# Softmax division on ScalarE, two taps per unit, norm roots through a GpSimd power, 512-column feed-forward products

### Which function is being tuned?

```python
def rms_norm(x, g):
    y = x * lax.rsqrt(jnp.mean(x * x, axis=-1, keepdims=True) + EPS)
    return y * g
...
for layer in range(DEPTH):
    xn = rms_norm(h, mix_norm_g[layer])
    a = xn @ w_in[layer]
    y_conv = conv_branch(a[..., :o1], ...)    # GLU, depthwise conv of 31 taps, layer norm, swish, @ out_w
    y_sgu = sgu_branch(a[..., o1:o2], ...)    # gelu, layer norm, mixing over 128 positions, @ out_w
    y_attn = attn_branch(a[..., o2:o3], ...)  # scores + bias, softmax, @ v, @ out_w (8 heads)
    g = jax.nn.sigmoid(a[..., o3:] + b_gate[layer])
    h = h + (g0 * y_conv + g1 * y_sgu + g2 * y_attn) @ w_out[layer]
    xn = rms_norm(h, ffn_norm_g[layer])
    if layer % 2 == 0:
        h = h + (jax.nn.silu(xn @ wg) * (xn @ wu)) @ wd
    else:
        h = h + moe_swiglu(xn, ...)
return rms_norm(h, final_norm_g)
```

### What does the change do?

The reciprocal of a head's row sums stays on VectorE, and the two multiplications by it go to ScalarE. VectorE's taps are done two per unit from unit 4 to 14, none in 15 to 18, two from unit 19. Four RMS norms get their root from a GpSimd power and one Newton step on VectorE, with the factors folded: GpSimd gives z = (s + D eps)^(-1/2), and VectorE z (48 - 16 (s + D eps) z z). In the dense feed-forward the high part of the weights is multiplied by both parts of the activations in one matmul of 512 columns, whose halves VectorE adds while it empties the bank; the SiLU and the product then read SBUF. Declarations of semaphores are left out here.

```diff
-        x_hi = sb("x_hi", [P, 2048], F32R)
-        x_lo = sb("x_lo", [P, 2048], F32R)
+        x_parts = sb("x_parts", [P, 4096], F32R)
+        x_hi, x_lo = x_parts[:, 0:2048], x_parts[:, 2048:4096]
         br_ab = sb("br_ab", [P, 4096], F32R)
         br_c = sb("br_c", [P, 2048], F32R)
+        xT_both = x_parts[:, :].rearrange("p (s k t) -> p k s t", s=2, k=KD)
         xT_hi = x_hi[:, :].rearrange("p (k t) -> p k t", k=KD)
...
                                    .then_inc(s_exp, 1)
+                        if u == s + 2:
+                            act.wait_ge(s_inverse, heads + hd + 1)
+                            for q, (a, b) in enumerate(((0, 256), (256, 384))):
+                                act.activation(S[:, hd % 2, a:b], S[:, hd % 2, a:b], ACT.Copy,
+                                               scale=small[:, 16 + 2 * (hd % 2) + q:17 + 2 * (hd % 2) + q])\
+                                   .then_inc(p_ready, 1)
                         if u == s + 3:
...
             def ffn_silu(f, turn=None):
-                u = FFN_BASE + (2 + 3 * (f - 1) if f else 0)
-                act.wait_ge(unit_used, at(u + 1, turn, 12))
-                if f >= 2 or turn is not None:
-                    act.wait_ge(a_read[1], at(FFN_A_BASE // 2 + f - 1, turn, 4))
-                act.activation(f_sl[:, f % 2, :], bank[0][:, 0:T], ACT.Silu).then_inc(a_read[0], 1)
+                act.wait_ge(a_read[0], at(FFN_A_BASE // 2 + f + 1, turn, 4))
+                act.activation(f_sl[:, f % 2, :], f_sl[:, f % 2, :], ACT.Silu).then_inc(gate_done, 1)
...
-                act.wait_ge(a_read[1], at(FFN_A_BASE // 2 + f + 1, turn, 4))
+                act.wait_ge(f_mul, at(f + 1, turn, 4))
                 if f >= 2 or turn is not None:
...
+            def shifted_sum(order, n, i):
+
+                dve.wait_ge(sumsq, 2 * n + i + 1)
+                dve.tensor_scalar(root[:, i, 1:2], small[:, i:i + 1], D * EPS, None, ALU.add).then_inc(sum_ready, 1)
+                order.mark(dve.tensor_scalar(root[:, i, 0:1], small[:, i:i + 1], -16.0, -16.0 * D * EPS,
+                                             ALU.mult, ALU.add))
+
+            def refine_root(order, n, i):
+
+                z, t, v = rms[:, i:i + 1], root[:, i, 3:4], root[:, i, 0:1]
+                dve.wait_ge(root_made, 2 * n + i + 1)
+                dve.wait_ge(order.sem, order.value())
+                order.link(dve.tensor_scalar(t, z, z, v, ALU.mult, ALU.mult))
+                order.link(dve.tensor_scalar(z, t, 48.0, z, ALU.add, ALU.mult))
+
             def norm_scale(n, between=None):
-                sums = [small[:, i:i + 1] for i in range(NT)]
-                ready = lambda i: dve.wait_ge(sumsq, 2 * n + i + 1)
-                for i in rsqrt_steps(order, sums, 1.0 / D, ready, apart=between is not None):
+                shifted_sum(order, n, 0)
+                for i in range(NT):
+                    refine_root(order, n, i)
+                    if i == 0 and not between:
+                        shifted_sum(order, n, 1)
                     if n < 3:
...
                         between()
+                        shifted_sum(order, n, 1)
...
                             dve.wait_ge(s_exp, 2 * (heads + hd + 1))
-                            order.link(dve.reciprocal(small[:, 16 + par2:18 + par2], small[:, 12 + par2:14 + par2]))
-                            for q, (a, b) in enumerate(((0, 256), (256, 384))):
-                                dve.tensor_scalar(S[:, two, a:b], S[:, two, a:b],
-                                                  small[:, 16 + par2 + q:17 + par2 + q], None, ALU.mult)\
-                                   .then_inc(p_ready, 1)
+                            dve.reciprocal(small[:, 16 + par2:18 + par2], small[:, 12 + par2:14 + par2])\
+                               .then_inc(s_inverse, 1)
                     split_lo(base + u + AHEAD)
...
                     if u >= 4 and taps_done < 2 * (TAPS + 1):
-                        pace = 3 if u < 13 else 2 if u < 15 else 0 if u < 19 else 1 if u < 25 else 2
+                        pace = 2 if u < 15 else 0 if u < 19 else 2
                         for _ in range(min(pace, 2 * (TAPS + 1) - taps_done)):
...
+            def ffn_sum(b, f, turn=None):
+
+                u = FFN_BASE + (2 + 3 * (f - 1) if f else 0) + b
+                dve.wait_ge(unit_used, at(u + 1, turn, 12))
+                dst = (f_sl, f_h)[b][:, f % 2, :]
+                dve.tensor_reduce(dst, bank[b][:, :].rearrange("p (s t) -> p t s", s=2), AX.X, ALU.add)\
+                   .then_inc(a_read[b], 1)
+
             def ffn_mul(f, turn=None):
-                u = FFN_BASE + (2 + 3 * (f - 1) if f else 0) + 1
-                dve.wait_ge(unit_used, at(u + 1, turn, 12))
-                dve.wait_ge(a_read[0], at(FFN_A_BASE // 2 + f + 1, turn, 4))
-                dve.tensor_tensor(f_h[:, f % 2, :], f_sl[:, f % 2, :], bank[1][:, 0:T], ALU.mult)\
-                   .then_inc(a_read[1], 1)
+                dve.wait_ge(a_read[1], at(FFN_A_BASE // 2 + f + 1, turn, 4))
+                dve.wait_ge(gate_done, at(f + 1, turn, 4))
+                dve.tensor_tensor(f_h[:, f % 2, :], f_sl[:, f % 2, :], f_h[:, f % 2, :], ALU.mult)\
+                   .then_inc(f_mul, 1)
...
                 split_lo(u + AHEAD, turn)
+                ffn_sum(0, f, turn)
                 split_lo(u + 1 + AHEAD, turn)
+                ffn_sum(1, f, turn)
                 ffn_mul(f, turn)
...
             split_lo(FFN_BASE + AHEAD)
+            ffn_sum(0, 0)
             split_lo(FFN_BASE + 1 + AHEAD)
+            ffn_sum(1, 0)
             ffn_mul(0)
...
                     pe.wait_ge(a_read[b], at(FFN_A_BASE // 2 + f, turn, 4))
-                    if f == 0 and b == 0:
-                        ins = first_product(bank[b][:, 0:T], w, 1)
-                    else:
-                        ins = turned(bank[b][:, 0:T], w, 0, [xT_hi, xT_lo], KD)
+                    for k in range(KD):
+                        if f == 0 and b == 0:
+                            pe.wait_ge(xt_lo, KD + k + 1)
+                        pe.matmul(bank[b][:, 0:2 * T], w[0][:, k, :], xT_both[:, k, :, :], start=k == 0, stop=False)
+                        ins = pe.matmul(bank[b][:, 0:T], w[1][:, k, :], xT_hi[:, k, :],
+                                        start=False, stop=k == KD - 1)
                     ins.then_inc(unit_used, 1)
...
                                base=0, pattern=[[-1, P]], channel_multiplier=1).then_inc(consts, 1)
+
+            def norm_root(n):
+
+                for i in range(NT):
+                    pool.wait_ge(sum_ready, 2 * n + i + 1)
+                    pool.tensor_tensor(rms[:, i:i + 1], root[:, i, 1:2], minus_half[:, :], ALU.pow)\
+                        .then_inc(root_made, 1)
+
+            order.link(pool.memset(minus_half[:, :], -0.5))
+            norm_root(0)
             pool.wait_ge(rel_in, 16)
...
             load_params(1)
+            norm_root(1)
+            norm_root(2)
             conv_taps(1)
...
             pool.tensor_copy(token, token_i.rearrange("p (i s) -> p i s", i=NT)).then_inc(route_const, 1)
+            norm_root(3)
             for i in range(NT):
```

More of the change, by code:

```diff
@@ L184, in trunk @@
         rms = sb("rms", [P, NT])
+        minus_half = sb("minus_half", [P, 1])
         router = v_att[:, 0, 0:64].rearrange("p (k e) -> p k e", k=KD)
@@ L221, in trunk @@
             sem("sumsq"), sem("xn_ready"), sem("xt_made"), sem("xt_hi"), sem("xt_lo"))
+        root_made, sum_ready = sem("root_made"), sem("sum_ready")
         first_tile_made, h_ready = sem("first_tile_made"), sem("h_ready")
@@ L232, in trunk @@
             sem("pt_made"), sem("pt_read"), sem("o_made"), sem("o_hi"), sem("o_lo"))
+        s_inverse = sem("s_inverse")
         mrg_ready, mrg_hi_s, mrg_lo_s = sem("mrg_ready"), sem("mrg_hi"), sem("mrg_lo")
         fh_hi_s, fh_lo_s = sem("fh_hi"), sem("fh_lo")
+        gate_done, f_mul = sem("gate_done"), sem("f_mul")
         wide_loaded, xg_ready, tok_hi_s, tok_lo_s, route_read = (
```

### Where does the old version spend its time?

The page is one execution under the profiler, slowest core; times in us unless marked ns, Lnnn a source line. Parts: engine busy times, 40 slices in busy tenths (PEclk is TensorE's granted clock), DMA queues, the critical chain, the costliest instruction groups (busy, mean ns, idle before and its releaser), DMA issues.

```text
span 1685.5 us, 28115 instructions
## 1 busy us (share of the span) xinstructions
PE 1649.8 (98%) x9304; PEld 1437.9 (85%) x9304; DVE 1417.5 (84%) x1714; ACT 1169.8 (69%) x1470; POOL 159.9 (9%) x140
## 2 busy tenths in 40 slices
PE   8899999999998999999999999999999999999996
PEld 8889989999897999788888888888888888888885
DVE  7998766555699976699999998999999998999986
ACT  6676545444466754478878878878888888788784
POOL 1534000000043411000000000000000000000001
PEclk9999999999999999999999999999999999999998
DMA  9855656666474457499999999999999999999992
GB/s 302 225 171 147 207 151 189 185 186 187 143 183 142 148 165 221 127 346 386 370 357 388 368 359 381 371 357 384 361 366 377 368 359 377 364 368 380 351 383 101
DMA packets 318057, 476.10 MB, mean 282 GB/s; under 512 B 14832, under 2 KB 162320, under 8 KB 317984
## 3 DMA queue, kind: packets, MB, share of 16 engines
q1 hardware_dynamic: 314752, 464.58, 80.5%
q0 software_dynamic: 3232, 10.58, 2.1%
HBM read 472.61 MB, written 2.49 MB: 282 GB/s over the span
## 4 chain that ended last, share of the span: by engine, by line
PE 90%; DVE 7%; ACT 1%; issue 1%; POOL 0%; DMA 0%; DVEq 0%; SPq 0%; ACTq 0%; POOLq 0%
PE bank L1194 28%; PE bank L1196 28%; PE bank L1195 28%; DVE wlo L685 2%; DVE cacc L794 2%; PE bank L1456 1%; PE bank L1303 1%; PE bank L1427 1%; PE bank L1428 0%; PE bank L1323 0%; DVE root L716 0%; DVE h L769 0%; ACT whi L401 0%; PE bank L1313 0%; DVE rms L718 0%
## 5 line engine op out<-in xcount | busy, mean ns | idle before, releaser
L685 DVE TENSOR_TENSOR wlo<-raw,whi 128x1024 fp32r<-128x1024 f32 x882 | 1060.5, 1232 | 195.2 <-ACT whi L401 185.4
L401 ACT ACTIVATE whi<-raw 128x1024 fp32r<-128x1024 f32 x882 | 929.7, 1061 | 303.3 <-PE bank L1196 293.7
L1194 PE MATMUL bank<-whi,br_ab 128*128 128x512 f32 x968 | 383.4, 396 | 1.3 <-DVE br_ab L989 1.1
L1196 PE MATMUL bank<-whi,br_ab 128*128 128x512 f32 x968 | 378.0, 390 | 0.0
L1195 PE MATMUL bank<-wlo,br_ab 128*128 128x512 f32 x968 | 377.3, 390 | 0.0
L1194 PE MATMUL bank<-x_hi,whi 128*128 128x256 f32 x1056 | 303.6, 287 | 13.2 <-DVE wlo L685 9.9
L1195 PE MATMUL bank<-x_lo,whi 128*128 128x256 f32 x1056 | 300.3, 284 | 0.0
L1196 PE MATMUL bank<-x_hi,wlo 128*128 128x256 f32 x1056 | 300.2, 284 | 0.0
L1194 PEld LDWEIGHTS bank<-x_hi,whi 128*128 128x128 f32 x1056 | 204.0, 193 | 17.3 <-DVE wlo L685 11.3
L1196 PEld LDWEIGHTS bank<-whi,br_ab 128*128 128x128 f32 x968 | 182.1, 188 | 38.8
L1194 PEld LDWEIGHTS bank<-whi,br_ab 128*128 128x128 f32 x968 | 182.2, 188 | 37.3 <-issue 1.8
(11 more groups left out here) (224 smaller groups left out, 1417.6 us busy)
## 6 DMA issues: line engine op xcount, KB each, us to landing
raw<-in_moe_w_gate_dram SPq DMA_DIRECT2D x224, 512.0 KB, 5.4
raw<-in_moe_w_up_dram SPq DMA_DIRECT2D x224, 512.0 KB, 6.0
raw<-in_moe_w_down_dram SPq DMA_DIRECT2D x224, 512.0 KB, 5.2
raw<-in_w_in_dram SPq DMA_DIRECT2D x104, 512.0 KB, 4.0
raw<-in_ffn_w_gate_dram SPq DMA_DIRECT2D x22, 512.0 KB, 3.9
raw<-in_ffn_w_up_dram SPq DMA_DIRECT2D x22, 512.0 KB, 3.9
raw<-in_ffn_w_down_dram SPq DMA_DIRECT2D x22, 512.0 KB, 3.5
raw<-in_w_out_dram SPq DMA_DIRECT2D x16, 512.0 KB, 4.3
```

The costliest lines, as they stand in the source:

```text
L401: act.activation(whi[:, u % SPLIT, :], raw[:, u % RAW, :], ACT.Copy).then_inc(hi_made, 1)
L685: dve.tensor_tensor(wlo[:, u % SPLIT, :], raw[:, u % RAW, :], whi[:, u % SPLIT, :], ALU.subtract).then_inc(lo_made, 1)
L1194: pe.matmul(out_ap, a[0], b[0], start=first, stop=False)
L1196: return pe.matmul(out_ap, a[1], b[0], start=False, stop=last)
```

### How fast was the old version?

| what | value |
|---|---|
| median of 3 runs | 1687.2 us (1687.01 to 1687.31) |
| the profiled execution | time 1687.32 us, span 1685.5 us |
| TensorE busy, granted clock | 1649.8 us (98%), 0.993 |
| VectorE, ScalarE, GpSimd busy | 1417.5 (84%), 1169.8 (69%), 159.9 us (9%) |
| chain of waits, by engine | PE 90%, DVE 7%, ACT 1% |
| TensorE waiting for wlo (VectorE, L685) | once 4.7 us in the mix stage of layer 0 (5.2 in all), once 4.7 us in layer 1 |
| granted clock at 78 to 82, 82 to 86 us | 0.66, 0.92 |
| granted clock at 518 to 522 us | 0.80 |
| GpSimd: row_seen, one element a partition (L1711) | 7 times, mean 1262 ns |
| GpSimd: addition of 128x512 (L1668) | 60 times, mean 1562 ns |
| 300 to 400 us (feed-forward), busy | PE 100.0, DVE 51.8, ACT 44.7 us |
| 60 to 120 us, busy | PE 55.3, DVE 57.9, ACT 41.3 us |

### What happened to the run time?

The kernel needs nearly the same time, 0.42% less.

The changed kernel takes 1680.56 us (median of 6 runs, 1678.68 to 1681.45) beside 1687.2 us before (6 runs, 1686.86 to 1687.87): ratio 0.9958, 95% interval 0.9948 to 0.9968, so 6.6 us less. The prediction was 1678 us. The profiled execution took 1681.45 us, its span is 1679.7 us.

What follows compares the result with a forecast made beforehand. TensorE, busy 98% of the span, was taken as the bound: only shortening its work or waits counts. Terms 3.7 + 4.6 + 1.5 - 0.8 = 9.0 us gave 1678 us, between 1671 and 1686; faster 0.80, same 0.11, slower 0.09.

Steps and rivals of the forecast that it cites:

- the feed-forward's matmuls: Dense feed-forward: one 512-column matmul replacing two of 256 saves 0.011 us, 16 times in each of 22 steps: 3.7 us.
- TensorE's stall: Mix stages: TensorE waits 4.7 us per layer for a weight unit's low half; fewer early taps save 2.3 each, 4.6 us.
- the low clock behind it: Mix stages: low granted clock with and behind the stall costs about 4.5 us more; 1.5 us of it regained.
- 0.8 us lost in the norms: Norms: sum to scaling goes from 2.05 us a tile to 2.15 to 2.2, over eight tiles: 0.8 us lost.
- the price of GpSimd's power: Norms: the GpSimd operation in the new root chain was priced from its one-element addition, 1.26 us.
- eight tiles lie nearly bare: Norms: eight tiles' chains from sum to scaling lie nearly bare, so the longer chain loses 0.8 us.
- absorbs the two sums of a step at no cost: Dense feed-forward: VectorE, half idle there, absorbs two reductions per step; no cost was set against the 3.7 us.
- the taps return at units 19 to 24 at no cost: Mix stages: taps return at units 19 to 24, where splits are five units ahead; no effect expected.
- The division and ScalarE: Attention in the mix stages: the softmax division leaves VectorE and ScalarE has room; no effect expected.
- The rival that was named: Norms: a 4 us power loses 2.8 us a tile, 22 us in all, giving 1700 us; slower had 0.09.
- the other: Mix stages: the stall vanishes with its clock loss, giving near 1671 us; no separate chance given.

### Why the prediction came near the time, and which of its steps failed

The forecast was 9.0 us less, from 1687.2 to 1678 us; measured were 6.6 us less, 1680.56 us (ratio 0.9958, interval 0.9948 to 0.9968). The direction held and the time lay in the stated range of 1671 to 1686 us, but none of the four terms was met: 3.7 us for the feed-forward's matmuls, 4.6 and 1.5 us for TensorE's stall and the low clock behind it in the mix stages, and 0.8 us lost in the norms. That the time came near is in part luck, since their errors cancelled: the norms were 3.5 us better than forecast, the mix stages 4.6 and the feed-forward 1.8 worse.

**Main cause.** The largest part of the gain is the shorter way to the norms' root. Of the 5.8 us by which the two profiled spans differ (1685.5 and 1679.7), the four norms bring 2.7 us, the dense feed-forward 1.9 and the two mix stages 1.5, with 0.3 us given back in the experts' stage. (Norms 0 to 3 stand ahead of the mix stage of layer 0, the dense feed-forward, the mix stage of layer 1 and the experts; mix 0 and mix 1 are the two mix stages.) Here a mix stage begins with TensorE's first product. With VectorE's mark for the end of a norm, the start of the scaling of the second token tile, the norms took 9.93, 10.00, 6.46 and 10.31 us before and 9.08, 9.33, 5.75 and 9.33 with the change, 3.2 us less; but of norm 0's 0.85 us only 0.3 reached TensorE, whose first product began at 12.87 us before and at 12.55 after, and the mix stages are 1.0 us shorter by that mark. With the roots put back alone, the norms took 9.82, 10.00, 6.45 and 10.32 us again while every stage between them was as long as with the change or shorter. So the largest part came from the term that was forecast as a loss, and the largest forecast term, the mix stages, brought a quarter of what it should.

**Norms: forecast 0.8 us lost, measured 2.7 us gained.** Two steps failed. The first is the price of GpSimd's power. It was taken from an addition of one element a partition that took 1.26 us each of 7 times in the experts' stage; in the norm ahead of the dense feed-forward the power took 0.57 us, and the whole chain from sum to scaling 1.40 us instead of the 2.15 to 2.2 forecast, where it had been 2.05. The addition stood at a bad place: each of the 7 began 0.01 to 0.02 us after VectorE had begun the split of a weight unit, as here in the kernel before (start us, us):

```profile
788.42 2.58 DVE L685 TENSOR_TENSOR wlo<-raw,whi 128x1024 fp32r<-128x1024 f32 x2
788.44 1.26 POOL L1711 TENSOR_TENSOR row_seen<-ones 128x1 f32<-128x1 f32 x1 [96.87 <-DVE row_of_slot L1058]
```

That the split held it up is a reading of these rows; no run moved the addition. The power itself took longer in the same way where VectorE worked beside it: in norms 0 and 2 the second tile's took 1.06 and 1.05 us while VectorE was scaling the first tile, and the delay was mostly hidden behind that work. The second failed step is that eight tiles lie nearly bare. Eight times 0.65 us would be 5.2 us; each norm became shorter by about one tile's chain (0.67 and 0.71 us in norms 1 and 2), since the other tile's stands beside work that goes on anyway: in norm 1 beside TensorE's products for the second tile, in norm 2 beside the scaling of the first. Norm 3 gave 0.98 us.

**Dense feed-forward: forecast 3.7 us, measured 1.9.** The mechanism was right and the size off. The sum took a 512-column matmul at the 0.229 us it has in the down product, 0.349 us for the pair with a 256-column one. In the trace the 16 pairs of a step take 5.64 us, 0.353 each, so that a pair saves 0.007 us over three matmuls of 0.120 and not 0.011. That is 0.11 to 0.12 us a step, 2.4 to 2.6 us in 22 steps. The rest is the step that VectorE, half idle there, absorbs the two sums of a step at no cost: in the first feed-forward step, behind the norm, it was late with the first of them, and TensorE waited 0.70 us for the bank, which it did not before; 1.9 us are left. With the three 256-column matmuls put back this wait was gone and the stage took 190.13 us again, as before (190.14), beside 188.23 with the change. The Trainium skill (TensorE: Matmul & The Clock Gate, section Step-by-step: what each phase is for) puts matmuls back to back at N / 2.4 GHz and 2.5 ns, 216 ns for 512 columns and by the same rule 109 ns for 256 (an estimate). The trace has 229 and 120 ns, each with its own weight load, and the measurement decides.

**The stall: forecast 4.6 us of wait and 1.5 us of clock gained, measured 1.5 us for both mix stages.** The forecast was that fewer taps ahead of the gated branch's layer norm shorten TensorE's wait for the low half of a weight unit. They did, and by more than was said: that wait fell from 4.7 to 0.7 us in each layer, 4.0 us where 2.3 were forecast. The step that failed is the sentence that the taps return at units 19 to 24 at no cost, because splits are five units ahead. A wait of 2.4 us came in each layer 15 us behind it. The splits were ahead; but other work of VectorE has no such lead. At unit 22 it empties the banks that TensorE needs at unit 24, and from unit 23 on it gives the reciprocals for the probabilities that TensorE transposes. In layer 0 these rows of VectorE after the change show the stretch (start us, us):

```profile
73.57 6.82 DVE L693 TENSOR_TENSOR wlo<-raw,whi 128x1024 fp32r<-128x1024 f32 x4
80.31 1.90 DVE L820 SCALAR_TENSOR_TENSOR cacc<-cin,par,cacc 128x256 f32<-128x256 f32 x2
...
88.29 1.41 DVE L862 TENSOR_TENSOR v_sgu<-bank,bs_b 128x256 f32<-128x256 f32 x4
```

and these the same stretch before:

```profile
76.80 5.69 DVE L685 TENSOR_TENSOR wlo<-raw,whi 128x1024 fp32r<-128x1024 f32 x4
82.41 0.47 DVE L794 SCALAR_TENSOR_TENSOR cacc<-cin,par,cacc 128x256 f32<-128x256 f32 x1
...
89.15 1.41 DVE L839 TENSOR_TENSOR v_sgu<-bank,bs_b 128x256 f32<-128x256 f32 x4
```

VectorE began the four splits 3.2 us sooner; but it reached the emptying of the banks only 0.9 us sooner. The stretch between grew from 12.35 to 14.72 us: three more taps (1.2 us), the four splits 6.82 us instead of 5.69, and one pair of taps 1.90 us instead of the 0.87 of other pairs, less 0.9 us of idle time that VectorE had there before. GpSimd adds at that moment:

```profile
73.56 2.39 POOL L1714 TENSOR_TENSOR cacc<-cacc,stat 128x512 f32<-128x512 f32 x1 [0.90 <-POOL bias_t L1697]
76.38 1.79 POOL L1714 TENSOR_TENSOR cacc<-cacc,stat 128x512 f32<-128x512 f32 x1 [0.43 <-ACT stat L439]
80.22 1.31 POOL L1714 TENSOR_TENSOR cacc<-cacc,stat 128x512 f32<-128x512 f32 x1 [2.05 <-ACT stat L439]
```

Behind the banks it went on. VectorE's reciprocal for head 1 even came 0.7 us later than before (100.67 against 99.93 us): six more taps lie between the splits and it, and the last pair of them took 2.94 us, beside two more additions of GpSimd:

```profile
97.81 2.94 DVE L820 SCALAR_TENSOR_TENSOR cacc<-cin,par,cacc 128x256 f32<-128x256 f32 x2
95.28 5.18 POOL L1714 TENSOR_TENSOR cacc<-cacc,stat 128x512 f32<-128x512 f32 x2 [4.70 <-ACT stat L439]
```

Mix 0 follows from there: in every kernel but the one with the taps moved, the stage's first addition to `h` stands 137.55 to 137.62 us behind TensorE's transpose of head 1's probabilities, which is at 102.87 us before and at 101.72 after, at 103.70 with the old pace of taps put back alone, at 102.36 with the softmax division put back on VectorE alone, and at 99.72 with six taps of each layer left out of the computation. In layer 1 after, that transpose did not wait, and the granted clock was low behind the 2.4 us wait, at 0.59 and 0.56 over 8 us.

Two runs make this more than a reading. With the six taps of units 19 to 21 moved behind unit 22, the wait for the banks vanished and 7.7 us of waits for the probabilities came in its place; mix 0 and mix 1 stayed at 230.63 and 229.01 us (230.26 and 228.86 with the change). With the same six taps left out of the computation, the stages fell to 228.20 and 226.32 us and the kernel to 1676.14 us. Moved work of VectorE moved the wait, removed work shortened the stage. How the second came about stays partly open, since TensorE's waits fell by 0.7 and 0.2 us only and the granted clock no longer fell either. With the old pace put back alone the kernel took 1681.82 us, so the new pace is worth about 1.3 us by the medians, and 3.0 us by the two stages' lengths.

**The clock.** The step that failed is that a shorter stall gives 1.5 us of the lost clock back in the mix stages. Summed over windows of 4 us as 4 us x (1 - granted clock), 1.7 and 3.4 us of clock were lost in the two stages before, and the same after. The larger part of what was left of the stall stood again in one piece: in layer 0 TensorE stood for 2.40 us until 89.81 us, and the granted clock was 0.83 and then 0.75 over 4 us each, a mixture of the levels 2.4 and 1.2 GHz.

**The division and ScalarE: forecast no effect.** That was nearly so: with the division back on VectorE alone, 1681.34 us, mix 0 longer by 0.6 us and mix 1 the same.

The rival that was named, a power of 4 us and a time of 1700 us, did not come; the other, that the stall vanishes with its clock loss and the time is near 1671 us, would have needed VectorE's work to go and not to move. The split of the 5.8 us rests on one profiled execution of each kernel and is borne out by the stages of the kernels with one part put back. The timed medians bear it out in sign only: with the pace, the roots, the feed-forward or the division put back they rose by 1.3, 0.7, 0.7 and 0.8 us, 3.5 of the 6.6 us together, and each interval overlaps with that of the changed kernel. Which executions get the steps of 1.7 us of lost clock, and why the experts' stage gave 0.3 us back, stays open.

### What carries over to other kernels?

When an engine is full over a long stretch, look for every place where another engine needs it, not only the one where the longest wait stands: here work shifted past the first such place was paid at the next, and only work taken off the engine shortened the stage. Price a small operation in its own form, and look at what the neighbouring engine does at the moment of the row that gives the price, before its sign decides a term. Count how many of its repetitions really stand bare: of eight tiles about four did. Where executions differ by a fixed step of the clock, compare the lengths of stages between marks, since medians then hide terms of 1 to 2 us.

### What did the runs show of the hardware?

- GpSimd's power of one element a partition took 0.55 to 0.58 us, and 1.05 us when VectorE was scaling a tile of 128x1024 at the same time. An addition of the same size took 1.26 us in each of 7 places, where VectorE had begun the split of a weight unit (about 1.2 us) 0.01 to 0.02 us ahead of it; that the split held it up no run shows.
- VectorE's operations with two SBUF operands stretch beside GpSimd's additions: a pair of taps took 0.87 us alone, 1.90 us with the addition at 80.22 us beside it and 2.94 us beside two additions, and GpSimd's addition rose from 1562 to 1715 ns in the mean. The Trainium skill (SBUF — State Buffer, section SBUF: two separate sides) calls the pair of ports that the two engines share an exclusive lock: a VectorE operation with two SBUF inputs and a GpSimd operation that reads SBUF exclude each other, and the later one blocks until the other has ended. The trace agrees in the main, as the extra 1.03 us of the first pair is most of the addition's 1.31 us.
- Low clock came in steps of 1.7 us, summed as 4 us x (1 - granted clock). It followed the single wait of 2.40 us in the changed kernel (0.83 and 0.75 in layer 0, 0.59 and 0.56 in layer 1) and the waits of 4.7 us before; with the waits of layer 0 broken into 1.38, 1.97 and 1.02 us (taps moved) or 0.98 and 1.20 us (taps left out), the granted clock stayed at 1.00 there. In layer 1 with the taps moved, where the waits were 1.35 and 1.97 us, it fell all the same (1.7 us lost), so their length alone does not decide. A step less is not 1.7 us less of time: with the roots put back mix 1 had one step fewer and was 0.6 us shorter, and the experts' stage had one fewer and was 2.2 us shorter.
